# Second mixer of a two-block transformer: the last three input-projection blocks computed as three single-pass products from weights split in place, with two ring slots reserved for the rounded parts

**Trace summary.** How to read it: one execution, slowest core, us unless ns; L and a number is a source line. 1 busy time by engine, 2 the same in 40 slices (tenths; PEclk the granted TensorE clock), 3 DMA queues, 4 the chain that set the end, 5 groups by cost and what they waited for, 6 DMA issues and landing times.

```text
span 1999.3 us, 25271 instructions
## 1 busy us (share of the span) xinstructions
PE 1607.2 (80%) x10824; PEld 1197.5 (60%) x10824; DVE 693.0 (35%) x1125; ACT 505.3 (25%) x879; POOL 178.8 (9%) x127
## 2 busy tenths in 40 slices
PE   7999999999999999998563746479999855374746
PEld 7899998898999888883221312148898321131312
DVE  4556666555666567330100101016723000010101
ACT  3455554355555442120000000014212000000001
POOL 0010000101000037200000000003720000000000
PEclk9999999999999999999877878689999987787868
DMA  8317555432655663459999999999336999999997
GB/s 280 121 35 238 184 188 161 126 127 91 208 182 185 212 204 106 127 234 370 428 428 427 427 429 426 427 392 303 109 123 245 373 427 426 428 426 428 427 427 310
DMA packets 174164, 560.77 MB, mean 280 GB/s; under 512 B 12200, under 2 KB 134486, under 8 KB 146278
## 3 DMA queue, kind: packets, MB, share of 16 engines
q1 hardware_dynamic: 164838, 549.92, 71.2%
q10 hardware_dynamic: 9216, 9.24, 1.4%
HBM read 558.09 MB, written 1.05 MB: 280 GB/s over the span
## 4 chain that ended last, share of the span: by engine, by line
PE 45%; issue 24%; DMA 18%; PEld 7%; DVE 3%; ACT 2%; POOL 2%; SPq 0%; DVEq 0%; POOLq 0%; ACTq 0%; PEldq 0%
PE psum L1939 6%; DMA ring<-in_w_down 5%; PE psum L2464 5%; PE psum L1931 4%; DMA ring<-in_w_up 4%; DMA ring<-in_w_gate 4%; PE psum L2233 3%; PE psum L2220 2%; PE psum L2222 2%; PE psum L2221 2%; PE psum L2146 2%; PE psum L2300 2%; PEld psum L2233 2%; PEld psum L2222 2%; PEld psum L2220 2%
## 5 line engine op out<-in xcount | busy, mean ns | idle before, releaser
L2464 PE MATMUL psum<-ring,arena 128*32 128x512 f32 (+1 forms) x1600 | 285.5, 702 | 194.9 <-DMA ring<-in_w_down 81.6
L2464 PE MATMUL psum<-arena 128*32 128x512 f32 x1024 | 210.2, 708 | 136.5 <-DMA ring<-in_w_up 42.4
L2464 PEld LDWEIGHTS psum<-ring,arena 128*32 128x32 f32 x1600 | 71.2, 130 | 348.0 <-issue 345.0
L839 DVE TENSOR_TENSOR W<-ring,W 128x2048 fp32r<-128x2048 f32 (+1 forms) x96 | 213.8, 2228 | 166.1 <-ACT W L834 165.7
L834 ACT ACTIVATE W<-ring 128x2048 fp32r<-128x2048 f32 (+1 forms) x96 | 178.5, 1861 | 110.3 <-PE psum L2222 69.3
L2220 PE MATMUL psum<-XT,W 128*128 128x256 f32 x704 | 199.9, 284 | 0.1
L2222 PE MATMUL psum<-XT,W 128*128 128x256 f32 x704 | 199.2, 283 | 0.0
L2221 PE MATMUL psum<-XT,W 128*128 128x256 f32 x704 | 199.1, 283 | 0.0
L2464 PEld LDWEIGHTS psum<-arena 128*32 128x32 f32 x1024 | 50.5, 127 | 237.6 <-issue 237.3
L1881 DVE TENSOR_TENSOR arena<-arena,psum 128x512 f32<-128x512 f32 x16 | 11.0, 690 | 440.4 <-PE psum L2464 440.4
L1931 PE MATMUL psum<-XT,ring 128*128 128x256 f32 x640 | 139.4, 379 | 0.0
(11 more groups left out here) (278 smaller groups left out, 2508.8 us busy)
## 6 DMA issues: line engine op xcount, KB each, us to landing
ring<-in_w_down SPq DMA_DIRECT2D x36, 2048.0 KB, 30.0
ring<-in_w_up SPq DMA_DIRECT2D x32, 2048.0 KB, 29.1
ring<-in_w_up SPq DMA_DIRECT2D x58, 1024.0 KB, 5.3
ring<-in_w_in SPq DMA_DIRECT2D x56, 1024.0 KB, 9.2
ring<-in_w_gate SPq DMA_DIRECT2D x28, 2048.0 KB, 34.1
arena<-in_w_up SPq DMA_DIRECT2D x24, 2048.0 KB, 31.5
arena<-in_w_down SPq DMA_DIRECT2D x20, 2048.0 KB, 29.7
arena<-in_w_gate SPq DMA_DIRECT2D x20, 2048.0 KB, 30.1
```

The source lines that it names most:

```text
L839: nc.vector.tensor_tensor(W2[split_pair(v)][:, c], slot(v % SLOTS_1)[:, c], W1[split_pair(v)][:, c].bitcast(F32), ALU.subtract).then_inc(r ...
L2464: last = nc.tensor.matmul(psum[CAP * e:CAP * (e + 1), b, 0:cols.stop - cols.start], src[:, 4 * half + k, CAP * e:CAP * (e + 1)], tiles[e][ ...
```

**Starting point.**

| what | value |
|---|---|
| median of three runs (lowest, highest) | 2002.39 us (1999.89, 2003.45) |
| profiled execution: its time, its span | 2001.11 us, 1999.3 us |
| PE busy, its share of the span | 1607.2 us, 80% |
| DVE, ACT, POOL busy | 693.0, 505.3, 178.8 us |
| DMA, mean over the span | 280 GB/s |
| last three blocks of the projection, layer 0 | 822.77 to 843.50 us, PE never idle |
| second mixer, waits of PE from 749 to 854 us, layer 0 | 1.4 us, once, for POOL |
| granted clock of PE, 750 to 850 us | 1.00 |
| ACT busy, DVE busy, 820 to 840 us | 1.79 us, 1.34 us |
| split of a 1 MB weight tile in the first block: ACT copy, DVE subtraction | 1861 ns, 2228 ns each |
| loads of expert pieces issued 789 to 840 us; 870.0 to 893.4 us (1 MB each) | 7; 14 |
| from 940 to 1320 us, layer 0's experts | DMA share about 1.0, 426 to 428 GB/s, PE clock 0.71 to 0.8 |

**Computes.**

```python
def hybrid_mixer(xn, w_in, ret_g, hgrn_g, w_out, lb):
    proj = xn @ w_in                                   # (256, 1024) @ (1024, 9 * 512)
    rq, rk, rv, rg, hq, hf_fwd, hf_bwd, hi, hg = jnp.split(proj, splits, axis=-1)
    ...
    r_out = retention(rq, rk, rv) ... * ret_g * jax.nn.silu(rg)
    ...
    h_out = rms_norm(hgrn2(hq, hf_fwd, hf_bwd, hi), hgrn_g) * jax.nn.silu(hg)
    return jnp.concatenate([r_out, h_out], axis=-1) @ w_out

for layer in range(2):
    h = h + hybrid_mixer(rms_norm(h, norm1_g[layer]), w_in[layer], ...)
    h = h + expert_choice_ffn(rms_norm(h, norm2_g[layer]), w_router[layer], w_gate[layer], w_up[layer], w_down[layer])
```

**Patch.** Blocks 15, 16 and 17 no longer use float32 products. ACT copies the turned activations XT, rounded, to `late_x1` (in place of `z`), and DVE subtracts to `late_x2` (in place of `kk`), once those two are no longer read; for each of the three blocks ACT writes the rounded weights to one of two reserved ring slots, and DVE overwrites the loaded slot with the rest. PE then runs three products of type fp32r for each former one. The two reserved slots are claimed as ring uses 18 and 19, behind the 18 input blocks; the output projection's weights follow as uses 20 to 23, the expert pieces from use 24. The other homes move along by two slots.

```diff
--- before.py
+++ after.py
@@ -73,13 +73,15 @@
 EXPERTS, CAP, EFF = 16, 2 * S // 16, 1024
 GROUP = P // CAP
 N_GROUPS = EXPERTS // GROUP
-MIXER_USES = 18 + 4
+N_IN2, LATE_IN, LATE_BUFS = 18, 15, 2
+MIXER_USES = N_IN2 + LATE_BUFS + 4
+LAYER_SHIFT = MIXER_USES - 16
 ARENA_HOMES = 8
 EXTRA_AT = list(range(8, 8 + ARENA_HOMES)) + [20]
 PAIRS = D // 256
 SINGLE = [(0, 0, 0), (0, 0, 1), (0, 1, 0), (N_GROUPS - 1, 2, 1)]
 DOUBLE = [(g, mat, half) for g in range(N_GROUPS) for mat in range(3) for half in range(2) if (g, mat, half) not in SINGLE]
-DOUBLE_HOMES = [(0, 2), (0, 4), (1, 0), (1, 2), (1, 4), (1, 6), (0, 6), (0, 8), (0, 10), (0, 0)]
+DOUBLE_HOMES = [(0, 4), (0, 6), (1, 0), (1, 2), (1, 4), (1, 6), (0, 8), (0, 10), (0, 0), (0, 2)]
 N_DOUBLES = len(DOUBLE) * GROUP
 QUAD_SEMS = 3
 TINY = 2.0 ** -60
@@ -112,17 +114,22 @@
 
 def ring_slot(lay, use):
 
-    return (SLOTS // 2 * lay + use) % SLOTS
+    return (LAYER_SHIFT * lay + use) % SLOTS
 
 
 def single_home(lay, g, mat, pair, e):
 
     if g:
-        return (ring_slot(lay, 2 + e), None) if pair == PAIRS - 2 else (None, e)
+        return (ring_slot(lay, 4 + e), None) if pair == PAIRS - 2 else (None, e)
     n = (mat * PAIRS + pair) * GROUP + e
     if n in EXTRA_AT:
         return None, EXTRA_AT.index(n)
     return ring_slot(lay, MIXER_USES + n - sum(x < n for x in EXTRA_AT)), None
+
+
+def late_buffer(lay, i):
+
+    return ring_slot(lay, N_IN2 + (i - LATE_IN) % LATE_BUFS)
 
 
 def double_home(lay, u):
@@ -258,8 +265,8 @@
 PER_PASS = {
     "mla_weights_loaded": (80, 0, 0), "sums_of_squares": (16, 16, 0), "mean_squares": (2, 2, 0),
     "rms_ready": (2, 2, 0), "first_tokens_normalised": (4, 4, 0), "last_tokens_normalised": (4, 4, 0),
-    "turned_in_psum": (12, 12, 0), "turned_first_parts_by_dve": (4, 0, 0), "turned_first_parts_by_act": (12, 0, 0),
-    "turned_second_parts": (19, 0, 0), "weights_first_parts": (49, 0, 0), "weights_second_parts": (49, 0, 0),
+    "turned_in_psum": (12, 12, 0), "turned_first_parts_by_dve": (4, 0, 0), "turned_first_parts_by_act": (12, 1, 0),
+    "turned_second_parts": (19, 1, 0), "weights_first_parts": (49, 3, 0), "weights_second_parts": (49, 3, 0),
     "hidden_before_the_split": (11, 0, 0), "hidden_first_parts": (11, 0, 0), "turned_by_dve": (2, 6, 0),
     "turned_by_act": (2, 6, 0), "projected": (16, 0, 0), "bank_emptied_by_act": (6, 0, 0),
     "bank_emptied_by_dve": (6, 0, 0), "latent_squares": (4, 0, 0), "latent_rms_argument": (2, 0, 0),
@@ -437,8 +444,20 @@
         def heads(t):
             return t.rearrange("p (h s) -> p h s", h=HEADS)
 
+        cursor[0] += -cursor[0] % 8
+        z_at = cursor[0]
         z = place(2 * HEADS * S)
+        kk_at = cursor[0]
         kk = place(2 * HEADS * S)
+        late_x1 = in_place_of("late_x1", arena, z_at, [P, KD, S])
+        late_x2 = in_place_of("late_x2", arena, kk_at, [P, KD, S])
+
+        def late_tile(name, s):
+            return in_place_of(name, ring, s * SLOT_W, [P, SLOT_W])
+
+        LATE = range(LATE_IN, N_IN2)
+        late_w1 = [[late_tile(f"late_w1_{lay}_{b}", ring_slot(lay, N_IN2 + b)) for b in range(LATE_BUFS)] for lay in range(DEPTH)]
+        late_w2 = [{i: late_tile(f"late_w2_{lay}_{i}", ring_slot(lay, i)) for i in LATE} for lay in range(DEPTH)]
         e_ = place(2 * HEADS * S)
         ng = place(2 * HEADS * S)
         l1 = place(2 * HEADS * S)
@@ -503,7 +522,7 @@
 
         def quad_loaded(lay, q):
 
-            return slot_loaded[ring_slot(lay, 2 + q % QUAD_SEMS)]
+            return slot_loaded[ring_slot(lay, 4 + q % QUAD_SEMS)]
 
         s_lamr = sem("lambda_rows")
         wu_loaded = sem("mla_weights_loaded")
@@ -893,6 +912,10 @@
                     else:
                         load(ring_slot(lay, u), columns(w["w_in_2"], lay, c0, 256), 256)
                     u += 1
+                for b in range(LATE_BUFS):
+                    claim(ring_slot(lay, u))
+                    sp.sem_inc(slot_loaded[ring_slot(lay, u)], 16)
+                    u += 1
                 for i in range(4):
                     load(ring_slot(lay, u), columns(w["w_out_2"], lay, 256 * i, 256), 256)
                     u += 1
@@ -1328,7 +1351,28 @@
                 for l in range(1, len(HALVES)):
                     empty(ITEM_AT["in", 5 + l])
                     level_exp(l)
-                for i in range(5 + len(HALVES), 18):
+                act.wait_ge(sub_dve, past(sub_dve) + len(HALVES))
+                act.wait_ge(sub_pool, past(sub_pool) + len(HALVES))
+                nc.scalar.activation(late_x1[:, :, :], XT[:, :, :], ACT.Copy).then_inc(xt1_act, 1)
+
+                def late_round(i):
+
+                    if i < LATE_IN + LATE_BUFS:
+                        act.wait_ge(slot_loaded[late_buffer(lay, i)], 16)
+                        act.sem_clear(slot_loaded[late_buffer(lay, i)])
+                    else:
+                        act.wait_ge(proj2, past(proj2) + ITEM_AT["in", i - LATE_BUFS] + 1)
+                    act.wait_ge(slot_loaded[ring_slot(lay, i)], 16)
+                    act.sem_clear(slot_loaded[ring_slot(lay, i)])
+                    nc.scalar.activation(late_w1[lay][(i - LATE_IN) % LATE_BUFS][:, :], slot(ring_slot(lay, i)),
+                                         ACT.Copy).then_inc(rounded, 1)
+
+                late_round(LATE_IN)
+                for i in range(5 + len(HALVES), N_IN2):
+                    if i == LATE_IN - 1:
+                        late_round(LATE_IN + 1)
+                    if i == LATE_IN:
+                        late_round(LATE_IN + 2)
                     empty(ITEM_AT["in", i])
 
                 for t in range(TT):
@@ -1781,6 +1825,13 @@
                     nc.vector.tensor_tensor(x2, x2, rot_t[:, i % 2], ALU.add).then_inc(rotated, 1)
 
                 dve.wait_ge(const2_in, 16 * (2 + DEPTH))
+                def late_rest(i):
+
+                    dve.wait_ge(rounded, past(rounded) + i - LATE_IN + 1)
+                    nc.vector.tensor_tensor(late_w2[lay][i][:, :], slot(ring_slot(lay, i)),
+                                            late_w1[lay][(i - LATE_IN) % LATE_BUFS][:, :].bitcast(F32),
+                                            ALU.subtract).then_inc(rest, 1)
+
                 for it in range(LEVELS + 2):
                     if it < len(HALVES):
                         exponents(it)
@@ -1788,8 +1839,17 @@
                         level_queries(it - 1)
                     if it >= 2:
                         merge(it - 2)
+                    if it == LEVELS:
+                        dve.wait_ge(mul_pool, past(mul_pool) + LEVELS)
+                        dve.wait_ge(xt1_act, past(xt1_act) + 1)
+                        nc.vector.tensor_tensor(late_x2[:, :, :], XT[:, :, :], late_x1[:, :, :].bitcast(F32),
+                                                ALU.subtract).then_inc(xt_rest, 1)
+                        late_rest(LATE_IN)
                     if 5 <= it < 9:
                         rotate(it - 5)
+
+                late_rest(LATE_IN + 1)
+                late_rest(LATE_IN + 2)
 
                 dve.wait_ge(decay_in, 16 * (lay + 1))
                 for h in range(HEADS):
@@ -2251,6 +2311,15 @@
                 idle_products(7, IDLE_PRODUCTS["expert sums" if lay else "first mixer"])
                 turn_normed(pe, past, 0, 0)
 
+                def late_product(out, t, w1, w2):
+
+                    rows = slice(t * P, (t + 1) * P)
+                    for k in range(KD):
+                        nc.tensor.matmul(out, late_x1[:, k, rows], w1[:, k, :], start=(k == 0), stop=False)
+                        nc.tensor.matmul(out, late_x1[:, k, rows], w2[:, k, :], start=False, stop=False)
+                        last = nc.tensor.matmul(out, late_x2[:, k, rows], w1[:, k, :], start=False, stop=(k == KD - 1))
+                    return last
+
                 def item(n):
                     kind, i = ITEMS[n]
                     bank = psum[:, 4 + n % 4, :]
@@ -2260,6 +2329,18 @@
                         pe.wait_ge(own, past(own) + count)
                     if kind == "in":
                         name = IN2_BLOCKS[i][0]
+                        if i >= LATE_IN:
+                            if i == LATE_IN:
+                                pe.wait_ge(xt_rest, past(xt_rest) + 1)
+                            pe.wait_ge(rest, past(rest) + i - LATE_IN + 1)
+                            w1, w2 = (t.rearrange("p (k n) -> p k n", k=8)
+                                      for t in (late_w1[lay][(i - LATE_IN) % LATE_BUFS], late_w2[lay][i]))
+                            for m in range(2):
+                                last = late_product(bank[:, m * S:(m + 1) * S], m, w1, w2)
+                            last.then_inc(proj2, 1)
+                            release(proj2, past(proj2) + n + 1,
+                                    [ring_slot(lay, i)] + ([late_buffer(lay, i)] if i >= N_IN2 - LATE_BUFS else []))
+                            return
```

(4 more changed lines are left out.)

**Estimate beforehand.** PE was taken to set the pace where the change acts, with transfers bounding the experts' stage. Of 3.45 us saved per layer, 3.3 and 2.7 us remain: 2002.4 - 6.0 = 1996.4 us, range 1993.8 to 2001.0.

**After the run.** The edit hardly moved the run time (-0.39%).

| kernel | median (lowest to highest) | profiled execution, its span |
|---|---|---|
| before | 1999.74 us (1999.12 to 2003.45), six runs | 2001.11 us, 1999.3 us |
| changed | 1992.73 us (1990.38 to 1994.15), six runs | 1990.38 us, 1988.6 us |

The ratio of changed to before is 0.9961, with a 95% interval of 0.9951 to 0.9972: the change makes the kernel faster by 7.8 us (5.6 to 9.8). The medians differ by 7.0 us. The three runs of before that stood ahead of the prediction had a median of 2002.39 us; three more brought it to 1999.74.

A forecast was written before the change was run, and what follows sets the result against it.

The forecast's parts named there:

- a give-back of 0.9 us by the experts' stage: Experts' stage: of 3.45 us saved per layer, only 3.3 us in layer 0 and 2.7 us in layer 1 are kept.
- the base: Whole kernel before the change: 2002.4 us, from which the predicted saving of 6.0 us was subtracted.
- PE sets the pace there, and three single-pass products are cheaper than one float32 product: Blocks 15 to 17 up to the score items: 5.76 us per block instead of 6.91, saving 3.45 us per layer.
- ACT and DVE split the weights in time: Blocks 15 to 17: 1.9 us of copies, 2.2 us of subtractions; block 17's rest ready near 833, due 834.3, no wait.
- Two pieces loaded later fit into idle transfer time: Start of the experts' stage: two pieces, 4.9 us of transfers per layer, mostly fit where the DMA engines idled.
- the strongest rival: Experts' stage: transfers bound it, 4.9 us paid against 3.45 saved per layer, giving 2005.3 us; no chance of its own stated.
- The experts' stage starts "about 3.3 us earlier in layer 0 and, with less slack, 2.7 us earlier in layer 1": Experts' stage in both layers: starts earlier by these amounts and keeps that lead to its end, 6.0 us in sum.

**Why the prediction missed its range, though its mechanism held.**

The change makes the kernel 7.8 us faster (ratio 0.9961, 0.9951 to 0.9972; measured again, 0.9962). The main cause is PE time: from the first product of the last three blocks of the input projection to the next work, the score items, it is 17.18 us instead of 20.73 in layer 0, and 17.18 instead of 20.72 in layer 1, together 7.1 us. The long stages behind took none of it back. Against a kernel that only reserves the two slots and keeps float32 products, the changed kernel was 6.3 us faster (1993.81 against 2000.13 us). The forecast was a gain of 6.0 us and a time of 1996.4 us, with a range of 1993.8 to 2001.0; measured were 1992.73 us, 1.1 us below the range. Two terms of the sum were wrong in size: a give-back of 0.9 us by the experts' stage, which did not come, and the base. Point by point:

- **PE sets the pace there, and three single-pass products are cheaper than one float32 product: right.** Forecast were 3.45 us per layer from a spacing of 0.120 us, measured 3.55 and 3.54. The product took 0.119 us, and the three blocks ran without a gap. The Trainium skill, FP8 and Floating Point Precision, section TensorE Precision Notes, states that a true float32 product makes four passes through the array. The trace agrees in sign, not in full size: by passes alone three for four would save 25%, and the blocks got 17% shorter, since a float32 product took 0.432 us, 0.108 per pass, and a single-pass product 0.119.
- **ACT and DVE split the weights in time: right.** The rest of block 17 was ready 1.1 us before PE came to it; with a third of the products left out, so that PE came earlier, PE waited 0.51 us for it.
- **Two pieces loaded later fit into idle transfer time: right.** With the reserved slots alone, and float32 products as before, no change was clear of the noise (ratio 0.9993, 0.9984 to 1.0002), where paying 4.9 us per layer would have given 1.005. In the 35 us around the first slots that the experts release, the changed kernel moved 14.2 million bytes instead of 12.1, nearly the two pieces. The room is limited: two further slots reserved cost 6.1 us in all (1999.88 against 1993.81 us). So the strongest rival, that late pieces are paid in full (2005.3 us), was wrong for the first two pieces and mostly right for the next two.
- **The experts' stage starts "about 3.3 us earlier in layer 0 and, with less slack, 2.7 us earlier in layer 1": this step failed.** Against 3.45 us saved in each layer it took back 0.15 and 0.75 us, for want of idle transfer time. The stages from the score items on took 501.21 and 507.26 us before, and 501.30 and 506.85 with the reserved slots alone; in two profiles of the changed kernel they took 500.85 and 501.88, and 506.70 and 506.73. On the mean that is 0.1 us given back in layer 0, within the 1.0 us between the two profiles, and nothing in layer 1. Layer 1 had a little less idle time, as forecast, but enough: against a rate of 427 GB/s, the same 35 us had room for 6.5 us of transfers in layer 0 and 6.2 in layer 1, where the two pieces need 4.9, and 1.7 and 0.9 us were left after the change. The forecast had counted idle time by the busy share of the DMA engines, 4.0 us and about 1.5 more before the second release. For that second part the row of before shows 0.9 us (5 us at a share of 0.82); and a window that counts as 0.78 busy moved only 269 GB/s of 427, so the share left room out.
- **The base was too high for this comparison, and the range too narrow: also a failed term.** The sum was taken off 2002.39 us, the median of three runs; over six runs the same kernel had 1999.74. Of the 3.7 us by which the forecast was too long, 2.65 are the base and 1.0 is the gain (7.0 us between the medians). Off the base that was used, even the gain of 7.8 us gives 1994.6 us, inside the range. So whether the time fell inside or outside was partly luck: in another set, with 21 and 6 runs, the two kernels had medians of 2001.93 and 1993.81 us, the latter just inside. The range left 2.6 us on the fast side, less than the spread of before's own three runs (3.6 us).

The remaining 0.7 us between 7.1 and 7.8 is within the interval and is not explained by a run. In the two profiles 10.7 us stand between the spans; 1.8 of them lie in the first block, whose instructions are the same, and 0.9 in the mixers ahead of the three blocks, a part that varied by 0.9 us over the six profiles. Neither is shown to belong to the gain.

**What to carry over.**

Time saved on the engine that sets the pace reaches the end through a stage bound by transfers if the restart of the transfers moves along with it, because that stage then moves as a whole; ask first what the restart hangs on. What a later or smaller prefetch (loading ahead) costs is not its bytes over the bandwidth but what is left of them after the idle time of the DMA engines up to the point where transfers become the limit; here that held two pieces and, of the next two, about a third in layer 0 and a fifth in layer 1. Count that idle time by the bytes that a stretch moved against those of a full one, not by the busy share alone. Take a forecast in microseconds off a base only as sharp as its few runs, and widen the range by their spread.

**What was not expected of the hardware.**

- The same instructions at the start ran at different rates in different executions. In the windows from 16 to 20 us PE did 18 products before, 34 in the changed kernel, and 21 in the second profile of the changed kernel, where alone of the three the granted clock shows it (0.65). Before, the products started 0.21 us apart until 19.96 us and 0.12 us apart from then on; in the changed kernel they stood 0.12 apart from the second one on. Sixteen products fewer are about 1.9 us, the size of the 1.8 us by which the two profiles differ at the end of the first block; but the second profile of the changed kernel, with 21, reached it earliest of all, so this alone does not account for the start. The rows of before, of the changed kernel, and of the changed kernel again:

```profile
16.00:20.00 4.00, 3.81 (x18) 3.84 (x19) 3.84 (x8) 0.83 (x1) 0.00 (x0) 1.00 1.15 340
```

```profile
16.00:20.00 4.00, 4.00 (x34) 4.00 (x35) 3.59 (x7) 0.59 (x1) 0.00 (x0) 1.00 1.16 337
```

```profile
16.00:20.00 4.00, 3.69 (x21) 3.72 (x22) 3.96 (x8) 1.34 (x2) 0.00 (x0) 0.65 1.10 354
```

- A single-pass product of 128x128 by 128x256 took 0.119 us at full granted clock, 10% more than a quarter of a float32 product (0.108), with weight loads recorded busy for all of the 17.18 us. Whether the weight load sets the spacing was not tried.
- In the experts' stage the DMA engines kept 426 to 428 GB/s over hundreds of microseconds. The Trainium skill, Perfetto Trace Analysis, section Roofline, states about 435 GB/s for the 16 DMA engines of a core together; the trace agrees within 2%.
